# A hybrid GLA/S5 decoder layer with FFN: S5 shuffles and matmuls regrouped, weight casts moved, half of FFN group 0 placed in the mixer's tail

## The diff under test

- The S5 shuffle is 16 transfers of 16 KB for each block after both halves of `u` in place of 2 x 16 of 8 KB; `u` is stored token-major to allow this.
- The S5 output products with `DG` and `KT` are joined: one matmul for all token positions that share a weight (blocks 1 to 8).
- `w_gate` and `w_up` are cast in 64 quarter-size pieces, each issued when a named PE step of the mixer is done. `w_down` no longer has a bf16 copy in HBM: after the mixer GpSimd's queue casts it from fp32 straight into SBUF.
- All `w_in` casts are on ScalarE; the products `CAre`, `CAimN` move from VectorE to GpSimd.
- The FFN weights are split in halves over four regions. Gate and up of group 0's first 11 of 22 slices are issued in the last merge of the mixer, among the back part of block 8. Its norms and loads move ahead accordingly; the norms of group 1 move from slice 2 to slice 12.

```diff
 # SyncE, FRONT: shuffle
-            for fh in range(2):
-                yield (21, 27.5)[fh]
-                s.wait_ge(*T.at("u", b.idx, fh))
...
-                        s.dma_start(out=U4[32 * s_:32 * s_ + 32, 8 * fh + j:8 * fh + 8:4, 0:b.ncx],
-                                    in_=u[32 * j:32 * j + 32, 2 * fh:2 * fh + 2, s_, 0:b.ncx]).then_inc(
+            yield 27.5
+            s.wait_ge(*T.at("u", b.idx, 0))
+            s.wait_ge(*T.at("u", b.idx, 1))
...
+                    s.dma_start(out=U4[32 * s_:32 * s_ + 32, j, :, 0:b.ncx],
+                                in_=u[32 * j:32 * j + 32, s_, :, 0:b.ncx]).then_inc(*T.up("dma_u4", ("U4", b.idx), by=16))
 # TensorE, BACK: S5 output
-                for s_ in range(T5):
-                    for part in range(2):
-                        mm(W[:, oc], lhsT=DG[:, ft, part, :], rhs=ucol(s_),
...
-                    for tau in range(s_ + 1):
-                        mm(W[:, oc], lhsT=KT[:, ft, tau, :], rhs=ucol(s_ - tau), start=False, stop=False,
+                    for part in range(2):
+                        mm(Wt, lhsT=DG[:, ft, part, :], rhs=u[:, :, ft, :], ...)
+                    for tau in range(T5):
+                        mm(Wt[:, tau:T5, :], lhsT=KT[:, ft, tau, :], rhs=u[:, 0:T5 - tau, ft, :], ...)
 # GpSimd: casts
-            merge([MIDG(blocks[i])])
-            convert(6)
-        convert(100)
+            merge([MIDG(blocks[i]), CASTS(i)])
+        g.wait_ge(*T.at("mixer_pe"))
+        g.wait_ge(*T.at("mixer_dve"))
+        for k in range(NFF):
+            if k == NFF // 2:
+                g.wait_ge(*T.at("x1_out", 16))
+                g.wait_ge(*T.at("x1_out", 15))
+            g.dma_start(out=wds[k // 11][:, k % 11, :], in_=w_down[k * 128:(k + 1) * 128, :]).then_inc(
+                *T.up("dma_wd", ("wd",), by=16))
+        def CASTS(i):
+            for ft in range(4):
+                yield (4, 7, 11, 15)[ft]
+                g.wait_ge(*T.at("full", "C", i, ft))
+                convert()
...
 # TensorE, the tail of the mixer
+            for n in (2, 3):
+                yield (0.5, 0.6)[n - 2]
+                tr(n)
+            for ff in range(TFF):
+                yield 16 + 3.5 * ff
+                if ff == 0:
+                    p.wait_ge(*T.at("h2T", 3))
+                gate_up(0, ff)
```

More of the change, by code:

```diff
@@ L17 @@
 NFF = 22
+FH = DFF // 2
 SEQ = 2048
@@ L221, in build_once @@
         "bbre", "bbim", "t256a", "t256b", "AB_Sp", "CAre", "CAimN", "tCA", "tCB")]
+    spare = wo.rearrange("p a b -> p (a b)").bitcast(F32)
+    tPA, tPB = [resh(spare[:, 1280 * i:1280 * i + 1280], [T5 + 1, 16, 16]) for i in range(2)]
     ABre, ABim = AB_t[:, 0, :, :, :], AB_t[:, 1, :, :, :]
@@ L257, in build_once, with nextgroup, spots @@
     gfirst = [0, 4, 8, 12, 16]
-    WCOL = [0, 256, 768, 1792, DFF]
+    TFF = NFF // 2
+    def nextgroup(gi):
+        return list(range(gfirst[gi + 1], min(gfirst[gi + 1] + 4, 17))) if gi + 1 < len(groups) else []
+    def spots(gi):
+        return (14, 16, 18, 20) if gi == 0 else (6, 10, 14, 18)
     def Xv(b):
@@ L275, in pipeline @@
         merge(norm(0))
-        merge([FRONT(blocks[0])] + norm(1))
+        merge([FRONT(blocks[0])] + norm(1) + ([START()] if START else []))
         for i in range(nb + 1):
@@ L339, in pool_prog, with pwb, xb, nq @@
         asel(col1, [[8, NSEQ]], 7, -1, ("col1",))
+        T.after(g, "pool_tables")
+        g.wait_ge(*T.at("params"))
+        g.wait_ge(*T.at("PW"))
+        def pwb(pw):
+            return pw.unsqueeze(3).to_broadcast([128, T5 + 1, 16, 16])
+        def xb(x):
+            return x.unsqueeze(1).to_broadcast([128, T5 + 1, 16, 16])
+        def nq(ins, *events):
+            ins.then_inc(*T.up("pool_tables", *events))
+        nq(g.tensor_tensor(CAre, xb(Cre), pwb(PWre), ALU.mult))
+        nq(g.tensor_tensor(tPA, xb(Cim), pwb(PWim), ALU.mult))
+        nq(g.tensor_tensor(CAimN, xb(Cre), pwb(PWim), ALU.mult))
+        seq(g.tensor_tensor(tPB, xb(Cim), pwb(PWre), ALU.mult))
+        nq(g.tensor_tensor(CAre, CAre, tPA, ALU.subtract))
+        seq(g.tensor_tensor(CAimN, CAimN, tPB, ALU.add))
+        seq(g.tensor_scalar(CAimN, CAimN, -1.0, None, ALU.mult), ("CA",))
         g.wait_ge(*T.at("wcast", 7))
-        g.wait_ge(*T.at("wcast", 6))
         for k in range(4):
@@ L347, in pool_prog, with convert @@
         cvt = []
[L348 to L359, removed]
+        for half in range(2):
+            for dst, src, nm in ((wg_b, w_gate, "wg"), (wu_b, w_up, "wu")):
+                for kt in range(8):
+                    for c0 in (half * FH, half * FH + FH // 2):
+                        cvt.append((dst[kt * 128:(kt + 1) * 128, c0:c0 + FH // 2],
+                                    src[kt * 128:(kt + 1) * 128, c0:c0 + FH // 2], nm, half))
+        def convert():
+            if cvt:
+                dst, src, nm, half = cvt.pop(0)
+                g.dma_start(out=dst, in_=src).then_inc(*T.up("dma_%s%d_cast" % (nm, half), ("cast", nm, half), by=16))
+        def CASTS(i):
[3 more added lines that the diff above has]
+                convert()
+            if i < LAST:
+                for fh in range(2):
+                    yield (19, 25)[fh]
+                    g.wait_ge(*T.at("full", "u", i + 1, fh))
+                    convert()
+                for ti in range(2):
+                    yield (39, 41)[ti]
+                    g.wait_ge(*T.at("full", "kv", i + 1, ti))
+                    convert()
         def MIDG(b):
@@ L396, in sp_prog, with STATES @@
                     s.dma_start(out=xt[k][0:ntok, :], in_=src).then_inc(*T.up("dma_x%d" % k, ("xt", k), by=16))
[L397 to L403, removed]
+                s.dma_start(out=wgk[0:17, :], in_=wgk_d).then_inc(*T.up("dma_vec", ("vec",), by=16))
+        def STATES():
+            yield 3
+            s.wait_ge(*T.at("setup_dve"))
+            s.wait_ge(*T.at("setup_act"))
+            s.wait_ge(*T.at("setup_pe"))
+            s.wait_ge(*T.at("wcast", 7))
+            s.dma_start(out=h0t.rearrange("p a b c -> p (a b c)"), in_=h0d).then_inc(*T.up("dma_h0", ("h0t",), by=16))
+            s.dma_start(out=S0.rearrange("p a b c -> p (a b c)"), in_=sgla).then_inc(*T.up("dma_S0", ("S0",), by=16))
         def NORM(b):
@@ L467, in xload, with wload_ffn @@
                 *T.up("dma_x1r%d" % (n % 2), ("x1r", n), by=16))
[L469 to L475, removed]
+        def wload_ffn(nm, half, dst, src):
+            s.wait_ge(*T.at("cast", nm, half))
+            for kt in range(8):
+                s.dma_start(out=dst[:, kt, :], in_=src[kt * 128:(kt + 1) * 128, half * FH:(half + 1) * FH]).then_inc(
+                    *T.up("dma_%s%d" % (nm, half), (nm, half), by=16))
         def TAIL(i):
@@ L480, in TAIL @@
                 s.wait_ge(*T.at("full", "g", LAST, 1))
-                wcols("wg", wg, wg_b)
+                wload_ffn("wg", 0, wgs[0], wg_b)
+                wload_ffn("wu", 0, wus[0], wu_b)
+                yield 24
+                s.wait_ge(*T.at("carry", LAST))
+                s.wait_ge(*T.at("full", "C", LAST, 3))
+                s.wait_ge(*T.at("attT", LAST))
+                s.dma_start(out=gpre_row, in_=g_pre_ffn.partition_broadcast(128)).then_inc(
+                    *T.up("dma_gpre", ("gpre_row",), by=16))
+                xload(0)
+                xload(1)
+                yield 37
+                xload(2)
+                xload(3)
                 return
@@ L484, in TAIL @@
             s.wait_ge(*T.at("Hpb", LAST))
[L485 to L489, removed]
-            s.wait_ge(*T.at("mixg", LAST))
-            wcols("wu", wu, wu_b)
-        pipeline(FRONT, MIDG, MIDS, BACK, NORM, TAIL)
+            s.wait_ge(*T.at("mixg", LAST))
+            wload_ffn("wg", 1, wgs[1], wg_b)
+            yield 16
+            s.wait_ge(*T.at("full", "E", LAST))
+            wload_ffn("wu", 1, wus[1], wu_b)
+            yield 24
+            xload(4)
+            xload(5)
+        pipeline(FRONT, MIDG, MIDS, BACK, NORM, TAIL, STATES)
         s.wait_ge(*T.at("Sg", LAST, 3))
@@ L508, in sp_prog @@
             if gi + 1 < len(groups):
-                for n in range(gfirst[gi + 1], min(gfirst[gi + 1] + 4, 17)):
+                for n in range(max(6, gfirst[gi + 1]), min(gfirst[gi + 1] + 4, 17)):
                     xload(n)
@@ L749, in MIDS @@
                 bk = take("v", "C", b.idx, ft)
-                p.wait_ge(*T.at("U4", b.idx, ft | 1))
+                if ft == 0:
+                    p.wait_ge(*T.at("U4", b.idx))
                 if b.first and ft == 0:
@@ L768, in BACK @@
                         p.wait_ge(*T.at("tables_dve"))
[L770 to L778, removed]
[L779 to L786 removed]
+                Wt = W[:, ft * BT:ft * BT + nt].rearrange("p (c s) -> p s c", s=T5)
@@ new lines, in BACK @@
+                if b.first:
+                    uf = u[:, :, ft, 0:SCOL].rearrange("p s (q l) -> p s q l", l=3)[:, :, :, 1:3]
```

(157 more changed lines are left out.)

92 lines of the change are left out of this document (42 added, 50 removed).

## The computation

```python
h = rms_norm(x, g_pre_mix)
q, k, v, g, gk_lr, u = split(h @ w_in)               # w_in is 1024 x 2064
lg = log_sigmoid(gk_lr @ w_gk2 + b_gk) / 16
o, S = gla_chunked(q / 8, k, v, lg, S0, chunk=64)     # 4 heads, dk 64, dv 128
o = rms_norm(o, gla_norm) * silu(g)
y, h_re, h_im = s5_scan(u, ...)                       # 32 groups of 16, 64 complex states
y = gelu(y); y = rms_norm(y * sigmoid(y @ w_s5_glu), s5_norm)
x = x + rms_norm(concat(o, y) @ w_o, g_post_mix)
h = rms_norm(x, g_pre_ffn)
f = (silu(h @ w_gate) * (h @ w_up)) @ w_down          # 1024 -> 2816 -> 1024
x = x + rms_norm(f, g_post_ffn)                       # also out: S, h_re, h_im
```

## Baseline

| what | number |
|---|---|
| median of 3 runs, lowest to highest | 1161.59 us, 1156.64 to 1286.01 us |
| the profiled execution's time, its span | 1167.41 us, 1165.8 us |
| busy share PE, DVE, ACT | 77%, 46%, 40% |
| software DMA queue (the fp32 to bf16 casts) | 19.93 MB, 12.4% of 16 engines' span |
| GLU product on PE (L800), start in the chain of waits, blocks 0, 1, 2, 3, 4, 7, 8 | 184.15, 255.78, 318.17, 363.70, 409.37, 544.20, 610.03 us |
| last output projection of the mixer on the chain | 627.66 us, for 3.47 us |

### Profiler output for the unedited kernel

The page is one execution under the profiler, slowest core; times in us unless marked ns, Lnnn a source line. Parts: engine busy times, 40 slices in busy tenths (PEclk is TensorE's granted clock), DMA queues, the critical chain, the costliest instruction groups (busy, mean ns, idle before and its releaser), DMA issues.

```text
span 1165.8 us, 19595 instructions; the slowest of 8 cores (1150.0 to 1165.8 us)
## 1 busy us (share of the span) xinstructions
PE 903.2 (77%) x7080; PEld 509.1 (44%) x7136; DVE 540.7 (46%) x875; ACT 466.5 (40%) x821; POOL 60.4 (5%) x103
## 2 busy tenths in 40 slices
PE   0156565557688988988456499999999999999996
PEld 0044343344456656655132144444444444444454
DVE  6756845446588888888512122133213321322132
ACT  3426325336277576565243243125312531331122
POOL 2101201001011010100000000000000000000000
PEclk9996677769789999998667789999999999999999
DMA  5591495947652542316462710131013101300130
GB/s 186 157 200 42 87 123 106 117 95 102 133 119 77 152 101 78 97 46 205 155 210 105 258 50 1 37 127 55 1 37 127 55 1 37 127 1 1 37 109 19
DMA packets 56624, 109.84 MB, mean 94 GB/s; under 512 B 27473, under 2 KB 32226, under 8 KB 54514
## 3 DMA queue, kind: packets, MB, share of 16 engines
q1 hardware_dynamic: 53330, 88.66, 24.1%
q0 software_dynamic: 3200, 19.93, 12.4%
HBM read 105.83 MB, written 37.63 MB: 123 GB/s over the span
## 4 chain that ended last, share of the span: by engine, by line
PE 58%; DMA 12%; DVE 11%; SPq 6%; ACT 6%; issue 5%; DVEq 0%; ACTq 0%
PE bankA L859 13%; PE bankV L859 13%; PE pairW L872 7%; PE pairO L872 6%; SPq L422 5%; DMA U<-uT 4%; DMA glas<-S 4%; PE bankA L581 3%; PE pairW L789 2%; PE pairW L782 2%; PE pairO L820 2%; DMA x1r<-x_scratch 2%; PE bankA L594 1%; PE pairW L785 1%; PE pairW L800 1%
## 5 line engine op out<-in xcount | busy, mean ns | idle before, releaser
L859 PE MATMUL bankA<-h2T,wg 128*128 128x512 bf16 (+1 forms) x866 | 180.6, 349 | 23.8 <-ACT sgt L1179 23.1
L859 PE MATMUL bankV<-h2T,wu 128*128 128x512 bf16 (+1 forms) x863 | 180.5, 350 | 1.7 <-DVE actT L1590 0.8
L1590 DVE TENSOR_TENSOR actT<-sgt,bankV 128x512 bf16<-128x512 f32 (+1 forms) x110 | 66.4, 607 | 204.4 <-PE bankV L859 190.9
L1179 ACT ACTIVATE sgt<-bankA 128x512 f32<-128x512 f32 (+1 forms) x110 | 57.5, 533 | 170.6 <-PE bankA L859 166.4
L859 PEld LDWEIGHTS bankA<-h2T,wg 128*128 128x128 bf16 x880 | 79.3, 98 | 105.0 <-issue 26.3
L859 PEld LDWEIGHTS bankV<-h2T,wu 128*128 128x128 bf16 x880 | 80.4, 99 | 86.5 <-issue 5.3
L581 PE MATMUL bankA<-hT,win 128*128 128x256 bf16 (+3 forms) x648 | 86.3, 297 | 12.6 <-ACT vb L963 11.4
L872 PE MATMUL pairW<-wd,actT 128*128 128x512 bf16 x389 | 86.4, 379 | 5.4 <-DVE actT L1590 5.1
L581 PEld LDWEIGHTS bankA<-hT,win 128*128 128x128 bf16 (+1 forms) x648 | 67.0, 109 | 26.7 <-issue 14.8
L872 PE MATMUL pairO<-wd,actT 128*128 128x512 bf16 x345 | 76.9, 379 | 0.4
L872 PEld LDWEIGHTS pairW<-wd,actT 128*128 128x128 bf16 x396 | 38.4, 98 | 52.4 <-issue 6.9
(11 more groups left out here) (281 smaller groups left out, 1363.1 us busy)
## 6 DMA issues: line engine op xcount, KB each, us to landing
x_scratch<-xf SPq DMA_DIRECT2D x17, 512.0 KB, 3.2
x1r<-x_scratch SPq DMA_DIRECT2D x17, 512.0 KB, 4.7
x1o<-x_scratch SPq DMA_DIRECT2D x17, 512.0 KB, 4.2
wst<-w_in SPq DMA_DIRECT2D x8, 1032.0 KB, 9.5
xt<-xp SPq DMA_DIRECT2D x16, 512.0 KB, 7.1
xf<-xp SPq DMA_DIRECT2D x16, 512.0 KB, 5.4
yp<-ot SPq DMA_DIRECT2D x16, 512.0 KB, 2.9
wg_bf<-w_gate POOLq DMA_DIRECT2D x8, 704.0 KB, 24.5
```

Of the source, the lines that this page charges most:

```text
L859: ins = mm(bk[:, 0:ng], lhsT=wt[:, kt, ff * 128:(ff + 1) * 128], rhs=h2T[:, kt, 0:ng], start=kt == 0, stop=kt == 7)
L1179: actv(sgt[ff % 2][:, 0:ng], bank("a", "gate", gi, ff)[:, 0:ng], AF.Silu).then_inc(*T.up("act_ffn", ("free", "gate", gi, ff), ("sgt", gi, ...
L1590: tt(actT[:, ff, 0:ng], sgt[ff % 2][:, 0:ng], bank("v", "up", gi, ff)[:, 0:ng], ALU.mult).then_inc(*T.up("dve_ffn", ("free", "up", gi, ff) ...
```

## Timing with the edit

The kernel now needs 10.0% less time.

The kernel after took 1044.0 us (the median of 1043.7 and 1044.25 us; two further runs, in which one die ran at a lower clock than the other, are left out): 0.8996 of the time before, 95% interval 0.8932 to 0.906. The forecast was 1053 us.

The account below looks back on a forecast made before the run. Limits: early shuffles queued behind casts, nearly full TensorE with VectorE close behind in steady blocks, TensorE waits in the tail. Savings of 35, 20, 50 and 0 to 5 us, about 108 off 1161.6, gave 1053 us, range 1010 to 1095.

Parts of the forecast that it names:

- The early blocks: Between blocks 0 and 2: paced casts and half as many shuffle transfers bring both blocks near the steady pace, about 35 us saved.
- The steady blocks: From block 2 on: joined S5 output products cut TensorE's work, pace falls from 45.5 to about 42 us, 20 us over six blocks.
- The tail: Last blocks to first down product: eleven gate and up slices fill TensorE's holes, w_down cast takes 42 us; 50 us saved.
- The way to the other side: Slices ahead of block 8's chain, w_down cast at half rate: tail loses 40 us, early stalls stay, 1170 us; over 2% slower 0.03.
- the setup: Before the blocks: VectorE gives work away and GpSimd takes it, 0 to 5 us saved.

## Afterwards

### Why the prediction was right, and where it was not

The forecast of 1053 us, with 1010 to 1095 as its range, was right: the change brought the time from 1161.6 to 1044 us. The direction and the size stand on three terms, of which one was half of what came, one hardly came, and by another cause, and one came in the forecast size by a way that was counted only in part.

- **The early blocks: the main cause, mis-sized.** The prediction said that small shuffle transfers queue behind six casts issued at once, and counted 35 us. The lead of the kernel after grew to 78 us by the third block, of the 123 us between the two spans. What holds the small transfers is mainly the rows of the casts: cast by whole rows, 704 KB a transfer, a packet of the software queue took 2.0 us of a DMA engine, by quarter rows 0.16 us. With the whole-row bursts put back alone, everything else as after, a shuffle waited 39.8 us and the time rose by 45 us, to 0.938 of the time before. With the burst put back but quarter rows kept it rose by some 9 us, at the edge of the noise, and the longest wait for a shuffle on the chain was 9.1 us. With the narrow, halved shuffles put back alone it did not rise (0.9014 against 0.8996), so the wider shuffles that the prediction counted on too brought nothing that was measured. Quarter rows put alone into the kernel before brought it down by 28 us. A cut into quarter rows also makes smaller transfers, and the two were not tried apart. The Trainium skill ("DMA: Bandwidth & Descriptors", section "Queues, rings and completion order") says that a DMA engine takes turns between its queues and finishes a whole packet before it switches; the trace agrees. In it a shuffle beside 18 cast packets of 2.0 us on each engine waited 34.9 us, about the length of the burst.
- **Why it was mis-sized.** The prediction took the later blocks' pace, 45.5 us, as the floor for the early ones, and left out block 0. Block 0 gained 24.5 us on the slowest core: before, the write of the decode states stood on its chain with 45.2 us, while the first six casts were under way; with whole-row bursts and narrow shuffles put back it stood there again with 48.6 us. Six of the eight cores had no such wait before and started block 0's GLU product at 170 to 172 us, where the two others started it at 180 and 184; after, all start it at 154 to 156 us. And blocks 1 and 2 came to 40.3 and 43.9 us, below that pace.
- **The steady blocks: this step failed.** The prediction said that 24 wide matmuls in place of 72 narrow ones free TensorE of some 8 us a block, and that the pace falls from 45.5 to 42 us, 20 us in all. On the slowest core four blocks took 180.7 us before and 179.1 after. The step at fault took the busy times of pipelined matmuls, 10.4 us, as the time that goes with them, and put 2 us in their place, an estimate that no run shows: the wide ones were 7.9 us busy. Where TensorE ran without waits, the chain shows for one quarter of a block, all S5 output products together, 2.38 us before and 1.65 after: some 3 us a block, not 8. And not by the joining: with the products separate again a quarter took 1.68 us. What this run keeps is that the products with the state table (`CAT`) stand together behind the others and not eight by eight between them, which the prediction passed over; they alone went from 0.94 to 0.57 us a quarter. The pace did fall, by about 2 us, where nothing else intervened: from the GLU product of block 5 to that of block 6 every core took 45.9 us before and 43.4 to 43.7 after, and so it was with the products separate (43.4 to 44.1); with quarter rows put into the kernel before it stayed at 45.8 to 45.9. That the order of the products gave these 2 us fits the chain but was not tried by itself. The slowest core lost them again in blocks 3 to 5 (46.0, 46.8 and 47.0 us); in the first two of these TensorE stood 2.3 and 2.2 us without a wait that the profile names. A core without such a stop took 173.4 us for the four blocks. What causes these stops is open. The casts, now issued one by one through the mixer, are not the whole of it: with all of them out by block 2 a stop of 3.55 us came while GpSimd's queue moved nothing.
- **The tail: right in size, 46 us against 50, but counted in part.** The prediction had eleven gate and up slices, 38 us, move into TensorE's holes, so that the first down product starts 53 us after the mixer's last projection in place of 105; it started 64 us after. With all slices put back behind the mixer the kernel lost only 14 us. In that trace the down product starts 89.5 us after the last projection, so the slices save 26 us there; but block 8's own chain, from block 7's GLU product to the last projection, takes 66.7 us without them and 82.2 with them. Net they bring 10 of the 46 us. By the traces the other 36 us belong mostly to the loads and norms of FFN group 0 and the start of group 1. Before, the reload of the first rows for the norm was issued 31 us after block 7's GLU product, and TensorE's transposes of them stood in order ahead of parts of block 8's S5 output, so this waited; after, it was issued 8 us after it. And before, the third slice waited for group 1's norm, an 11.0 us reload that had been issued behind 22 loads of w_down; after, with that norm behind the thirteenth slice, a reload of 9.7 us still stands on the chain, but TensorE is busy 46.2 of the 51 us there. TensorE's granted clock rose too, from 0.66 of full speed between the GLU products of blocks 7 and 8 to 0.74. How the 36 us divide was read from the traces, not tried.
- **The way to the other side** came in small part. It had the w_down cast at half rate and block 8 held up. Block 8 was held up, by the 15 us above, less than the slices saved. The casts of w_down took 45 us from the first issue to the last landing, where 42 were forecast, and the down product waited for its last VectorE product and not for them; they had landed 6 us before.

The sum came out close because errors cancelled: on the slowest core, with the setup, 40 us too few for the early blocks, 19 us too many for the steady ones and 4 too many for the tail. That is luck. One sum in it is off without effect: 41.3 us of TensorE a block less 8.4 is 33 us and not 34, but VectorE's 39 us was what set the forecast pace.

### What to carry to other kernels

When a few small transfers are late, look at the size of the packets that share the DMA engines with them, and not only at how much is in flight: cutting the bulk transfers by columns gave most of the remedy at the same bytes (36 us between two runs that differ in the cut alone), and pacing them some 9 us, at the edge of the noise. Don't add up the busy times of pipelined matmuls as a price; take the step in the chain where TensorE runs without waits. Read the pace of a stage on all cores: the slowest one hid 2 us a block here. And before slices of the next stage are moved into a tail's holes, look at which loads and norms stand in front of that stage: here 36 of the tail's 46 us came without the slices.

### What was not expected of the hardware

Seven operations moved from VectorE to GpSimd, and VectorE's own small operations beside them took longer. Timeline of VectorE in the kernel before, in the setup:

```profile
16.61 0.42 DVE L1254 TENSOR_TENSOR bbim<-params_sb,fre 128x256 f32<-128x256 f32 x1
16.95 0.42 DVE L1255 TENSOR_TENSOR t256b<-params_sb,fim 128x256 f32<-128x256 f32 x1
```

The same two in the kernel after, and GpSimd beside them:

```profile
24.58 3.10 DVE L1343 TENSOR_TENSOR bbim<-params_sb,fre 128x256 f32<-128x256 f32 x1
27.60 3.10 DVE L1344 TENSOR_TENSOR t256b<-params_sb,fim 128x256 f32<-128x256 f32 x1
```

```profile
24.52 2.88 POOL L368 TENSOR_TENSOR CAre<-CAre,wo 128x1280 f32<-128x1280 f32 x1
27.35 3.06 POOL L369 TENSOR_TENSOR CAimN<-CAimN,wo 128x1280 f32<-128x1280 f32 x1
```

Each VectorE operation of 0.42 us now lasts about as long as the GpSimd operation beside it, 3.1 us against 2.9 and 3.1; VectorE reaches its first product for `AB_Sp` at 34.3 us in place of 18.3. The Trainium skill ("SBUF — State Buffer", section "SBUF: two separate sides") says that the two engines share a pair of ports, which the one that starts first holds for its whole instruction; the trace agrees, 0.42 against 3.10 us. The setup was 3.9 us shorter all the same. No run kept the seven operations on VectorE.
